# The last stage of an encoder layer: root of the norm moved behind the gate product, and the per-layer-input product made in place

**Profile.** How to read it: one execution, slowest core, us unless ns; L and a number is a source line. 1 busy time by engine, 2 the same in 40 slices (tenths; PEclk the granted TensorE clock), 3 DMA queues, 4 the chain that set the end, 5 groups by cost and what they waited for, 6 DMA issues and landing times.

```text
span 1892.3 us, 22084 instructions
## 1 busy us (share of the span) xinstructions
PE 1705.1 (90%) x6645; PEld 1145.7 (61%) x6646; DVE 815.7 (43%) x1362; ACT 426.4 (23%) x760; POOL 299.5 (16%) x432
## 2 busy tenths in 40 slices
PE   6998979999999999899999899999999999943765
PEld 6765744444476666455555667777776777723554
DVE  7479485666611211111763222222222222238784
ACT  3111243333511111111300122222222222221433
POOL 0000010000000000000054222222222222245420
PEclk9998579999999999999899999999999999976888
DMA  5791000000201010421443798788988978858651
GB/s 220 284 400 50 0 0 1 1 31 1 75 31 61 31 62 0 175 99 70 170 186 108 283 319 289 270 273 288 349 273 299 330 256 301 285 230 288 255 208 67
DMA packets 76436, 327.32 MB, mean 173 GB/s; under 512 B 13344, under 2 KB 15712, under 8 KB 66784
## 3 DMA queue, kind: packets, MB, share of 16 engines
q1 hardware_dynamic: 31600, 176.65, 27.0%
q0 software_dynamic: 36576, 116.42, 16.1%
q10 hardware_dynamic: 8208, 33.55, 4.5%
HBM read 238.47 MB, written 103.81 MB: 181 GB/s over the span
## 4 chain that ended last, share of the span: by engine, by line
PE 71%; issue 14%; DVE 8%; DMA 4%; ACT 2%; POOL 1%; SPq 0%; POOLq 0%; DVEq 0%; ACTq 0%
PE psum L1840 17%; PE psum L1859 8%; PE psum L1727 6%; PE psum L1652 6%; PE psum L1690 4%; PE psum L1828 4%; DVE h2t L1444 4%; PE psum L1706 3%; PE psum L1704 3%; PE psum L1705 3%; PE psum L1794 3%; PE psum L1638 2%; PE psum L1668 2%; PE psum L1669 2%; DMA xg<-hn_rows,idx 2%
## 5 line engine op out<-in xcount | busy, mean ns | idle before, releaser
L1840 PE MATMUL psum<-wexp,xgT 128*128 x1504 | 350.2, 386 | 20.8 <-issue 8.9
L1840 PEld LDWEIGHTS psum<-wexp,xgT 128*128 128x128 f32 x1504 | 278.7, 190 | 74.2 <-issue 38.3
L1859 PE MATMUL psum<-wexp,hidT 128*128 x376 | 176.8, 592 | 1.1 <-DVE hidT L1387 1.1
L1380 DVE TENSOR_TENSOR hid<-sgm,psum 128x128 f32<-128x128 f32 x94 | 27.1, 288 | 320.0 <-ACT sgm L535 320.0
L1652 PE MATMUL psum<-pexp,vaug 128*128 128x512 f32 x256 | 132.3, 598 | 0.0
L1828 PEld LDWEIGHTS psum<-const,xg 128*128 128x128 f32 x752 | 88.8, 142 | 59.2 <-issue 56.5
L1727 PE MATMUL psum<-wout,mergedT 128*128 128x512 f32 x256 | 114.4, 607 | 5.3 <-DMA wout<-in_w_out 5.3
L485 POOL DMA_DIRECT2D y_rows<-yb x94 | 53.6, 570 | 374.9 <-DVE yb L1393 196.3
L1393 DVE COPY yb<-psum 128x512 f32<-128x512 f32 x94 | 65.0, 692 | 110.5 <-PE psum L1859 110.5
L535 ACT ACTIVATE pexp<-psum 128x512 f32<-128x512 f32 x128 | 76.4, 597 | 157.6 <-PE psum L1669 157.6
L477 POOL DMA_INDIRECT xg<-hn_rows,idx x96 | 98.7, 1028 | 83.2 <-POOL idx L473 83.2
(11 more groups left out here) (272 smaller groups left out, 2626.8 us busy)
## 6 DMA issues: line engine op xcount, KB each, us to landing
wexp<-in_w_exp SPq DMA_DIRECT2D x64, 1536.0 KB, 8.1
y_rows<-yb POOLq DMA_DIRECT2D x94, 512.0 KB, 7.2
y_rows<-const ACTq DMA_DIRECT2D x1, 32768.0 KB, 89.1
wm<-in_w_merge SPq DMA_DIRECT2D x8, 1408.0 KB, 5.9
htile<-in_x SPq DMA_DIRECT2D x8, 512.0 KB, 3.8
h_rows<-htile SPq DMA_DIRECT2D x8, 512.0 KB, 2.6
hn_rows<-hntile SPq DMA_DIRECT2D x8, 512.0 KB, 2.6
prj_rows<-prj SPq DMA_DIRECT2D x8, 512.0 KB, 2.6
```

What stands on the lines that cost most here:

```text
L1840: ins = mm(psum[:, 2 + b, 0:2 * F], xgT[:, b, c, :], wexp[:, bass.ds(slot, 1), 2 * F * c:2 * F * c + 2 * F].rearrange("p a n -> p (a n)"), ...
L1859: ins = mm(psum[:, 5 + nh, :], hidT[:, b, :], wexp[:, bass.ds(slot, 1), at:at + HALF].rearrange("p a n -> p (a n)"), start=True, stop=True)
```

**Starting point.**

- median of 3 runs: 1900.14 us (1896.49 to 1901.12)
- the profiled execution's own time: 1894.16 us
- its span: 1892.3 us
- TensorE matmul busy: 1705.1 us (90%)
- VectorE busy: 815.7 us (43%)
- ScalarE busy: 426.4 us (23%)
- GpSimd busy: 299.5 us (16%)
- from 1680 to 1892 us: TensorE, VectorE, ScalarE, GpSimd busy: 112.3, 142.7, 65.7, 74.6 us
- from 900 to 945 us: TensorE, VectorE busy: 41.8, 34.2 us

**Task.**

```python
# h: (1024, 1024) float32, after attention, SSM and their residual
h = h + moe(rmsnorm(h, g_ffn), w_router, ...)            # 64 experts, top 8, plus a shared expert
ple_gate = jax.nn.sigmoid(rmsnorm(h, g_ple) @ w_ple_gate)  # 1024x1024
h = h + ple_gate * (p @ w_ple_proj)                      # p: 1024x256, w_ple_proj: 256x1024
return rmsnorm(h, g_final)

def rmsnorm(x, g):
    y = x * lax.rsqrt(jnp.mean(x * x, axis=-1, keepdims=True) + EPS)
    return y * g
```

**Change tried.**

`g_ple` is multiplied into `w_ple_gate` when that is split. The tile is no longer scaled before its transposes: the raw sum is transposed, and the reciprocal root of its mean square enters as the scale of the sigmoid. The product `p @ w_ple_proj` is no longer made in the middle stage and stored. Its transposes are made at the start of the last stage, its product there for each tile, and VectorE multiplies straight from PSUM. `h2t` has four buffers, and its first four tiles are loaded while the expert loop starts, as are `p` and `w_ple_proj`; the loop's small tiles now lie in three of the buffers that later take gathered rows. The position sums of the routing stand between the first and second of the shared expert's four pairs of products. The order of the last stage's steps changes on ScalarE, VectorE and TensorE, and the pair sums are cut into two and six.

```diff
--- before
+++ after
@@ -265,26 +263,25 @@
         shT = sb("shT", [P, 2, T])
         shs = sb("shs", [P, 2, HALF])
         h1t = sb("h1t", [P, 2, D])
-        h1p = [h1t, prj]
+        h1p = [h1t, h1u]
         free_to(moe_from)
         wpg = sb("wpg", [P, NC, D])
         gfin = sb("gfin", [P, D])
-        gple = sb("gple", [P, D])
-        loop_from = len(pool)
-        sgm = sb("sgm", [P, 2, F])
-        hid = sb("hid", [P, 2, F])
-        hidT = sb("hidT", [P, 2, SLOTS])
-        yb = sb("yb", [P, 2, D])
-        free_to(loop_from)
-
-        h2t = sb("h2t", [P, 5, D])
-        ht = sb("ht", [P, 2, D])
+        gplec = sb("gplec", [P, NC])
+        wpp = sb("wpp", [P, 2, D])
+        ptok = sb("ptok", [P, NT, PLE])
+        lp = sb("lp", [P, 3, D])
+        h2t = sb("h2t", [P, 4, D])
         pg = sb("pg", [P, 2, D])
-        prjt = sb("prjt", [P, 2, D])
-
-        yhigh = sb("yhigh", [P, 4, D])
+        pT = sb("pT", [P, 2, T])
+        yhigh = sb("yhigh", [P, D])
+
+        sgm, hid, hidT = (lp[:, 0, 2 * F * k:2 * F * k + 2 * F].rearrange("p (b n) -> p b n", b=2) for k in range(3))
+        yb = lp[:, 1:3, :]
+        junk = const[:, C_COS:C_COS + D]
+
         ylow = nc.alloc_sbuf_tensor_at("ylow", [P, 2 * TOPK - 4, D], F32, offset=at["wexp"])
-        ypair = [ylow[:, n, :] for n in range(2 * TOPK - 4)] + [yhigh[:, n, :] for n in range(4)]
+        ypair = [ylow[:, n, :] for n in range(2 * TOPK - 4)] + [lp[:, n, :] for n in range(3)] + [yhigh[:]]
 
         hp_hi, hp_lo = split_over("hp_hi", "xgT", [P, 2, NC, P]), split_over("hp_lo", "xg", [P, 2, NC, P])
...
@@ -368,15 +363,9 @@
 
 
             sp_.wait_ge(S("hnT_taken"), 2 * NT)
-            prj_tiles = prj_rows.rearrange("(i p) d -> i p d", p=P)
             dma(wsg[:], A["w_sh_gate_up"]).then_inc(S("ld_wsh"), 16)
             dma(wsd[:], A["w_sh_down"].rearrange("(c p) n -> p c n", p=P)).then_inc(S("ld_wsh"), 16)
-            for i in range(NT):
-                sp_.wait_ge(S("prj_done"), i + 1)
-                dma(prj_tiles[i], prj[:, i % 2, :]).then_inc(S(f"st_prj{i % 2}"), 16)
             h1_pairs = h1_rows.rearrange("(k i p) d -> k p i d", p=P, i=2)
-            for k in range(2):
-                sp_.wait_ge(S(f"st_prj{k}"), 16 * (NT // 2))
             for k in range(2):
                 dma(h1p[k][:], h1_pairs[k]).then_inc(S(f"ld_g{k}"), 16)
             for e in range(RING):
...
@@ -398,7 +387,12 @@
                 sp_.wait_ge(S(f"ld_w{e}"), 16)
                 sp_.nop().then_inc(S("w_ready"), 1)
             dma(gfin[:], A["g_final"].partition_broadcast(P)).then_inc(S("ld_last"), 16)
-            dma(gple[:], A["g_ple"].partition_broadcast(P)).then_inc(S("ld_last"), 16)
+            dma(gplec[:], A["g_ple"].rearrange("(c p) -> p c", p=P), allow_slow_non_contiguous=True)\
+                .then_inc(S("ld_last"), 16)
+            dma(wpp[:], A["w_ple_proj"].rearrange("(c p) n -> p c n", p=P)).then_inc(S("ld_last"), 16)
+            dma(ptok[:], A["p"].rearrange("(i p) d -> p i d", p=P)).then_inc(S("ld_last"), 16)
+            for i in range(4):
+                dma(h2t[:, i, :], h2_tiles[i]).then_inc(S(f"ld_e{i}"), 16)
             wpg_parts = wpg[:].rearrange("p c n -> p (c n)").rearrange("p (q n) -> p q n", q=E // RING)
             dma(wpg_parts[:, 0, :], A["w_ple_gate"][0]).then_inc(S("ld_last"), 16)
             with sp_.Fori(1, E // RING) as q:
...
@@ -418,19 +412,13 @@
                 sp_.nop().then_inc(S("w_ready"), 1)
 
 
-            sp_.wait_ge(S("moe_done"), 1)
-            for i in range(5):
-                dma(h2t[:, i, :], h2_tiles[i]).then_inc(S(f"ld_e{i}"), 16)
-                if 1 <= i < 3:
-                    dma(prjt[:, i - 1, :], prj_tiles[i - 1]).then_inc(S(f"ld_j{i - 1}"), 16)
             out_tiles = out.rearrange("(i p) d -> i p d", p=P)
             for i in range(NT):
+                if i + 4 < NT:
+                    sp_.wait_ge(S("h3_done"), i + 1)
+                    dma(h2t[:, i % 4, :], h2_tiles[i + 4]).then_inc(S(f"ld_e{i % 4}"), 16)
                 sp_.wait_ge(S("out_done"), i + 1)
                 dma(out_tiles[i], pg[:, i % 2, :]).then_inc(S(f"st_out{i % 2}"), 16)
-                if i + 5 < NT:
-                    dma(h2t[:, i % 5, :], h2_tiles[i + 5]).then_inc(S(f"ld_e{i % 5}"), 16)
-                if i + 2 < NT:
-                    dma(prjt[:, i % 2, :], prj_tiles[i + 2]).then_inc(S(f"ld_j{i % 2}"), 16)
             for k in range(2):
                 sp_.wait_ge(S(f"st_out{k}"), 16 * (NT // 2))
...
@@ -680,18 +668,6 @@
             act.wait_ge(S("h_stored"), NT)
             f(rt[:, 0].rearrange("p i e -> p (i e)"), psum[:, 7, :], ACT.Sigmoid).then_inc(S("sc_done"), 1)
 
-            for i in range(NT):
-                act.wait_ge(S("pT_ready"), i + 1)
-                f(pT[:, :, P * i:P * i + P], psum[:, 1 + i % 2, 0:2 * P].rearrange("p (c t) -> p c t", c=2),
-                  ACT.Copy).then_inc(S("pT_taken"), 1)
-            for i in range(NT):
-                b = 4 + 2 * (i % 2)
-                act.wait_ge(S("prj_ready"), i + 1)
-                if i >= 2:
-                    act.wait_ge(S(f"st_prj{i % 2}"), 16 * (i // 2))
-                f(prj[:, i % 2, :], psum[:, b:b + 2, :].rearrange("p k n -> p (k n)"), ACT.Copy)\
-                    .then_inc(S("prj_done"), 1)
-
             for n in range(4):
                 act.wait_ge(S("shgu_ready"), n + 1)
                 if n >= 2:
...
@@ -743,24 +719,30 @@
             take_y(last, 1, rounds + 1)
 
 
-            act.wait_ge(S("ld_last"), 16 * (E // RING + 2))
+            act.wait_ge(S("ld_last"), 16 * (E // RING + 4))
             for c in range(NC):
-                f(wpg_hi[:, c, :], wpg[:, c, :], ACT.Copy).then_inc(S("split_hi"), 1)
+                f(wpg_hi[:, c, :], wpg[:, c, :], ACT.Copy, scale=gplec[:, c:c + 1]).then_inc(S("split_hi"), 1)
+            for k in range(4):
+                act.wait_ge(S("pT_ready"), k + 1)
+                f(pT[:, k // 2, HALF * (k % 2):HALF * (k % 2) + HALF], psum[:, k, :], ACT.Copy)\
+                    .then_inc(S("pT_taken"), 1)
             act.wait_ge(S("moe_done"), 1)
 
             def gate_of(i):
                 b = 4 + 2 * (i % 2)
                 act.wait_ge(S("pg_ready"), i + 1)
+                act.wait_ge(S("rstd3"), i + 1)
                 if i >= 2:
                     act.wait_ge(S("out_done"), i - 1)
                     act.wait_ge(S(f"st_out{i % 2}"), 16 * (i // 2))
-                f(pg[:, i % 2, :], psum[:, b:b + 2, :].rearrange("p k n -> p (k n)"), ACT.Sigmoid)\
-                    .then_inc(S("pg_done"), 1)
+                f(pg[:, i % 2, :], psum[:, b:b + 2, :].rearrange("p k n -> p (k n)"), ACT.Sigmoid,
+                  scale=stat[:, 2, i:i + 1]).then_inc(S("pg_done"), 1)
 
             def norm_of(i):
 
                 act.wait_ge(S("h3_done"), i + 1)
-                own.add(f(prjt[:, i % 2, :], pg[:, i % 2, :], ACT.Square, accum_out=stat[:, 3, i:i + 1]))
+                own.wait()
+                own.add(f(junk, pg[:, i % 2, :], ACT.Square, accum_out=stat[:, 3, i:i + 1]))
                 own.wait()
                 f(stat[:, 4, i:i + 1], stat[:, 3, i:i + 1], ACT.Sqrt, scale=1.0 / D, bias=EPS)\
                     .then_inc(S("root4"), 1)
@@ -768,9 +750,8 @@
             def square_of(i):
 
                 act.wait_ge(S("h2_summed"), i + 1)
-                if i >= 2:
-                    act.wait_ge(S("ht_ready"), 2 * (i - 1))
-                own.add(f(ht[:, i % 2, :], h2t[:, i % 5, :], ACT.Square, accum_out=stat[:, 0, i:i + 1]))
+                own.wait()
+                own.add(f(junk, h2t[:, i % 4, :], ACT.Square, accum_out=stat[:, 0, i:i + 1]))
                 own.wait()
                 f(stat[:, 1, i:i + 1], stat[:, 0, i:i + 1], ACT.Sqrt, scale=1.0 / D, bias=EPS)\
                     .then_inc(S("root3"), 1)
@@ -778,23 +759,20 @@
             def take_ht(i):
 
                 for j in range(2):
-                    n = 2 * i + j
-                    act.wait_ge(S("ht_ready"), n + 1)
+                    act.wait_ge(S("ht_ready"), 2 * i + j + 1)
                     if i >= 2:
                         act.wait_ge(S("pg_ready"), i - 1)
-                    f(hp_hi[:, i % 2, 4 * j:4 * j + 4, :], psum[:, n % 4, :].rearrange("p (c t) -> p c t", c=4),
+                    f(hp_hi[:, i % 2, 4 * j:4 * j + 4, :], psum[:, j, :].rearrange("p (c t) -> p c t", c=4),
                       ACT.Copy).then_inc(S("split_hi"), 1)
 
-            square_of(0)
             for i in range(NT + 2):
-                if i >= 2:
-                    norm_of(i - 2)
-                if 1 <= i < NT:
-                    square_of(i)
                 if 1 <= i <= NT:
                     gate_of(i - 1)
                 if i < NT:
                     take_ht(i)
+                    square_of(i)
+                if i >= 2:
+                    norm_of(i - 2)
 
 
         @block.vector
...
@@ -1420,49 +1398,47 @@
 
             for c in range(NC):
```

(160 more changed lines are left out.)

**Predicted.** The last stage was taken as bounded by VectorE and its waits, the middle by VectorE's routing. About 32 us from the last stage, 0 to 2 us either way in the middle, perhaps 1 us lost in the loop: 1900.1 minus 33, 1867 us (1856 to 1880).

**After the run.** The kernel now needs 1.7% less time.

The kernel after the change takes 1869.69 us (median of 4 runs, 1866.72 to 1876.49), the kernel before 1900.63 us beside it. The ratio is 0.9834, with a 95% interval of 0.9802 to 0.9866: faster, by 31 us.

What follows compares the result with a forecast made beforehand.

Steps and rivals of the forecast that it cites:

- The middle gives nothing: Middle stage: 36 us of TensorE work leave, some 25 us idling replaces it; 0 to 2 us gain against as much loss.
- 17.3 us a tile after the change: Last stage: tiles follow every 17.3 us instead of 21.04, with VectorE at 15.8 us and TensorE nearly tying.
- 14 to 18 us from release to landing: Last stage: the eight gathers of a tile need 14 to 18 us from release to landing.
- TensorE's load of some 15.5 us: Last stage, per tile: projection 3.5 us, gate products about 11 us at full clock, transposes 1 us.
- Seven intervals save some 26 us: Last stage: going from 21.04 to 17.3 us a tile over seven intervals saves some 26 us.
- Less filling and draining: Last stage: less filling and draining helps bring its gain to about 32 us; no size of its own given.
- The start, 6 us sooner: Last stage's start: first pair sum, which waited 16.24 us for gathers sharing DMA engines with reloads, comes 6 us sooner.
- The end grows by the last projection, 3.5 us: Last stage's end: the last tile's projection adds 3.5 us.
- Stage: about 32 us: Last stage as a whole: gives about 32 us, counting intervals, start, end, and less filling and draining.
- the 1 us booked for its earlier loads: Expert loop: 4 MB of earlier loads may cost 1 us.
- The sum: 33 us off: Whole kernel: 1900.1 minus 33 is 1867 us.
- the middle's upper gain of 2 us: Middle stage: upper end of the booked 0 to 2 us gain, set against as much loss.

**Why the prediction was right, and where its terms were off.**

The time was forecast at 1867 us in a range of 1856 to 1880, and came out at 1869.69. The main cause of the gain is in the last stage: ScalarE's root of the norm left the chain on which VectorE works the tiles. With that part alone on the old kernel (norm weight and root folded into the gate, new order of VectorE's and ScalarE's steps) the time was 0.9824 of before, within the intervals all of the change's 0.9834; VectorE's wait for the root fell from 27.1 us to 1.4 us. With the fold but the old order the wait stayed at 27.0 us, and the stage gave 8.2 us in place of 30.3. The new order without the fold was not run: of a wait of 4.01 us, 2.57 us were an earlier tile's last norm, which ScalarE did first, so the order alone might have given much of the gain.

That the total came out so close owes something to luck, since errors of some 11 and 9 us in its terms cancel:

- **The middle gives nothing.** Said: 36 us of TensorE's work leave and are replaced by some 25 us of waiting and a start at a lower clock, gain or loss at most 2 us. Right, but for the 36 us, which are 32.2 by the rows (4.33, 13.90 and 13.95 us): with the projection left out of the middle alone the ratio to the kernel before was 0.9999 (0.9970 to 1.0029), and TensorE waited 25.07 us for the one-hot rows that the routing on VectorE releases (in the kernel after, VectorE was busy 23.72 of the 25.00 us from 942 to 967 us in which TensorE waited).
- **17.3 us a tile after the change.** The seven intervals average 17.5 us (122.76 / 7), but none is a steady 17.3. Two, 21.04 and 20.90 us, are as long as before, as their tiles' sums waited 4.34 and 3.89 us for gathers; the other five are 15.8 to 17.2 us. The gathers were priced too low: said were 14 to 18 us from release to landing, measured 20.3 and 19.3 us from the first gather's start to the sum. TensorE's load of some 15.5 us was right: with the gathers of the last six tiles left out the steady interval was 16.48 us, with TensorE busy 15.66 us of it and VectorE 15.25.
- **Seven intervals save some 26 us.** This term was mis-sized. 21.04 us was the interval of five of the seven; the first and the last were 15.9 and 16.7 us, as the low parts of the first two and the last two tiles start at 1730.78, 1746.69, 1851.92 and 1868.63 us. The seven intervals held 137.85 us and gave 15.09.
- **Less filling and draining.** This term has no number of its own; the forecast 32 us of the stage leave 3.5 for it beside 26 of the intervals, 6 of the start and 3.5 lost at the end. It gave 12.15 us. Before, the first tile's low part stood behind its scaling and all eight pair sums of the second tile; after, it stands behind two of them. From the first sum to the first low part it went from 25.35 to 13.20 us. This made up for most of the over-sized intervals. Counted by the reciprocals of the root instead of the low parts, the intervals give the same 15.0 us (140.78 to 125.79), and the 12 us show at the end of the stage instead, so they are filling and draining together. In the kernel with the fold alone, in the old order, it was still 24.05 us.
- **The start, 6 us sooner.** Off in size: 4.06 us (25.57 to 21.51 us from the last store to the first sum). With the fold and the new order alone, and the reloads where they were, it stayed at 25.39 us.
- **The end grows by the last projection, 3.5 us.** It grew by 2.71 us against the kernel before, and by 3.87 us against the kernel that has the same order but a stored product.
- **Stage: about 32 us.** It gave 28.59 us. The medians differ by 30.9 us; the rest lies within what the expert loop varies by itself (623.4 to 645.6 us from its first transposes to its last store, over profiled executions of three kernels whose loop differs in no more than one small load; 14 runs of the kernel before spread over 18.5 us). So the 1 us booked for its earlier loads can be neither confirmed nor denied.
- **The sum: 33 us off.** The 32 us of the stage and the 1 us lost in the loop make 31; 33 needs the middle's upper gain of 2 us, though as much loss was booked beside it. With the middle at nothing the same terms give 1869 us.

Of the whole change, then, the part that looks largest in busy time, moving the projection and its stores, is worth nothing here. In the last stage, beside the kernel with the fold and the new order alone, it won 3.9 us at the start, probably for the fewer reloads beside the first gathers, and lost 3.9 us at the end and 1.7 us between, where the product is now TensorE's work in a stage in which TensorE is nearly the limit.

**What to carry to other kernels.**

A row-wise factor that only scales a product's rows can wait until the product leaves PSUM; but folding it pays little (here 1.29 us a tile) until the engine programs are reordered, so that the factor is fetched after the work that does not need it. Look at what the other engine does during such a wait: here most of it was another tile's work that stood first in its program, and exchanging the two is worth trying before a fold. Before pricing a repeated interval, count how many times it occurs at full length, and look separately at what stands between the first input and the first product. Work taken off a busy engine is worth nothing in a stage where that engine arrives just in time for another's result: look for how long it would wait there.

**What the runs showed of the hardware.**

A switch of ScalarE's function table stands between a tile's square and its root, with 1.28 us and nothing behind it. On the timeline of ScalarE in the kernel after:

```profile
1796.82 0.21 ACT L523 ACTIVATION_READ_ACCUMULATOR const<-h2t 128x1 f32 x1
1797.05 1.28 ACT L523 ACT_TABLE_LOAD   x1
1798.35 0.20 ACT L523 ACTIVATE stat<-stat 128x1 f32<-128x1 f32 x1
```

The root starts 1.30 us after the load, so the switch costs 1.3 us here. Behind the first tile VectorE no longer waits for the root of the squares of `h2t`. In the kernel before, one such load, 1.28 us at 1772.62 us, stood within the 4.01 us that VectorE waited. The Trainium skill (ScalarE: Activation LUTs, section "What ACT_TABLE_LOAD costs") gives the load as about 1283 ns, which agrees, and adds about 1380 ns of drain for a switch; no such gap stands between these rows, and the measurement decides.

TensorE came back from its 25 us wait at half the clock: the granted clock was 0.50 from 967 to 971 us (1.2 of 2.4 GHz), where it was 1.00 in the kernel before, and 0.98 from 971 to 1000 us. A pair of 128x512 products that takes 1.02 us took 1.92 us at first. Such a restart cost some 2.5 us: the first two rounds of one-hot and shared products took 4.85 us (967.08 to 971.93) where they took 2.39 before (966.58 to 968.97). With that and the waits the middle stage was no shorter for having 32 us less to multiply: 144.1 us with the projection left out alone, 143.2 to 144.1 us with it in place.
